# First stage of a latent-attention transformer: inverse deviations behind the projections, shifts as extra columns

**Profiler page.** How to read it: one execution, slowest core, us unless ns; L and a number is a source line. 1 busy time by engine, 2 the same in 40 slices (tenths; PEclk the granted TensorE clock), 3 DMA queues, 4 the chain that set the end, 5 groups by cost and what they waited for, 6 DMA issues and landing times.

```text
span 972.1 us, 19442 instructions
## 1 busy us (share of the span) xinstructions
PE 931.8 (96%) x6866; PEld 868.9 (89%) x6866; DVE 707.8 (73%) x1134; ACT 534.5 (55%) x914; POOL 306.1 (31%) x272
## 2 busy tenths in 40 slices
PE   5988989899999999999979999999999999999996
PEld 5977557799999999988969999999999878999996
DVE  3998679779888777898886698655555774485764
ACT  3465655566665444555634566654444762574644
POOL 1952020128886011120051188740110000430012
PEclk9799989999999999999979999999999998899999
DMA  8856185167888777789647976556556423255421
GB/s 333 301 199 219 44 236 172 49 239 237 301 275 270 278 288 269 246 295 331 233 105 179 288 273 214 188 180 192 175 178 202 133 92 105 87 174 195 152 87 44
DMA packets 57268, 195.90 MB, mean 202 GB/s; under 512 B 6407, under 2 KB 10007, under 8 KB 56952
## 3 DMA queue, kind: packets, MB, share of 16 engines
q1 hardware_dynamic: 55528, 192.66, 59.4%
q0 software_dynamic: 1680, 2.44, 1.1%
HBM read 192.59 MB, written 1.44 MB: 200 GB/s over the span
## 4 chain that ended last, share of the span: by engine, by line
PE 82%; DVE 12%; issue 3%; ACT 2%; DMA 1%; POOL 0%; SPq 0%; DVEq 0%; ACTq 0%
PE bank L534 24%; PE bank L535 24%; PE bank L536 23%; DVE w_lo L1568 2%; DVE ada_raw L1575 1%; DVE products L1670 1%; PE bank L632 1%; PE bank L923 1%; PE bank L949 1%; DVE ada_raw L1670 1%; DMA x<-x_in 1%; PE bank L798 1%; DVE ada_more L1670 1%; PE bank L877 1%; DVE ada_raw L1583 1%
## 5 line engine op out<-in xcount | busy, mean ns | idle before, releaser
L1568 DVE TENSOR_TENSOR w_lo<-raw,w_hi 128x1024 fp32r<-128x1024 f32 (+1 forms) x261 | 338.2, 1297 | 92.6 <-ACT w_hi L1142 89.6
L1142 ACT ACTIVATE w_hi<-raw 128x1024 fp32r<-128x1024 f32 (+1 forms) x261 | 272.5, 1045 | 175.8 <-PE bank L536 167.3
L534 PE MATMUL bank<-act_hi,w_hi 128*128 128x258 f32 (+1 forms) x872 | 249.0, 286 | 0.0
L535 PE MATMUL bank<-act_lo,w_hi 128*128 128x258 f32 (+1 forms) x872 | 246.7, 283 | 0.0
L536 PE MATMUL bank<-act_hi,w_lo 128*128 128x258 f32 (+1 forms) x872 | 246.5, 283 | 0.0
L534 PEld LDWEIGHTS bank<-act_hi,w_hi 128*128 128x128 f32 x872 | 166.0, 190 | 2.4 <-issue 1.9
L535 PEld LDWEIGHTS bank<-act_lo,w_hi 128*128 128x128 f32 x872 | 166.1, 190 | 0.1
L536 PEld LDWEIGHTS bank<-act_hi,w_lo 128*128 128x128 f32 x872 | 166.2, 191 | 0.0
L534 PE MATMUL bank<-hid_hi,w_hi 128*128 128x256 f32 x512 | 143.9, 281 | 0.0
L535 PE MATMUL bank<-hid_lo,w_hi 128*128 128x256 f32 x512 | 143.9, 281 | 0.0
L536 PE MATMUL bank<-hid_hi,w_lo 128*128 128x256 f32 x512 | 143.9, 281 | 0.0
(11 more groups left out here) (353 smaller groups left out, 1809.8 us busy)
## 6 DMA issues: line engine op xcount, KB each, us to landing
raw<-weights SPq DMA_DIRECT2D x247, 512.0 KB, 3.9
ada_raw<-ada SPq DMA_DIRECT2D x88, 512.0 KB, 5.0
raw<-weights SPq DMA_DIRECT2D x14, 384.0 KB, 4.3
ada_more<-ada SPq DMA_DIRECT2D x8, 512.0 KB, 5.9
bias<-bias_by_distance SPq DMA_DIRECT2D x8, 256.0 KB, 6.8
x<-x_in SPq DMA_DIRECT2D x1, 1024.0 KB, 7.4
ctx<-ctx_in SPq DMA_DIRECT2D x1, 1024.0 KB, 9.4
out<-result SPq DMA_DIRECT2D x4, 256.0 KB, 2.7
```

Source lines behind the costliest of these rows:

```text
L534: pe.matmul(dst, w[0], a[0], start=start, stop=False)
L535: pe.matmul(dst, w[0], a[1], start=False, stop=False)
L1142: act.activation(w_hi[:, slot, 0:width_of(c)], raw[:, slot, 0:width_of(c)], ACT.Copy).then_inc(weight_hi, 1)
L1568: dve.tensor_tensor(w_lo[:, slot, 0:w], raw[:, slot, 0:w], w_hi[:, slot, 0:w].bitcast(fp32), ALU.subtract).then_inc(weight_lo, 1)
```

**Old kernel.**

- median of 3 runs: 971.33 us
- the profiled execution's own time: 973.88 us
- its span: 972.1 us
- mean granted TensorE clock: 0.97
- busy: PE / DVE / ACT / POOL: 931.8 / 707.8 / 534.5 / 306.1 us
- TensorE weight loads busy: 868.9 us
- DMA: 195.90 MB, mean 202 GB/s

**Computes.**

```python
def rmsnorm(x, g):
    y = x * lax.rsqrt(jnp.mean(x * x, axis=-1, keepdims=True) + EPS)
    return y * g

def modulate(x, g, shift, scale):
    return rmsnorm(x, g) * (1.0 + scale) + shift

# first layer, x: [256, 1024] tokens, y = ctx: [256, 1024]
m_lat = silu(c) @ ada_w[0] + ada_b[0]       # shifts, scales and gates of x
m_ctx = silu(c_ctx) @ ada_w[0] + ada_b[0]   # those of ctx
h_lat = modulate(x, norm_mix_g[0], sh_m, sc_m)
h_ctx = modulate(y, norm_mix_g[0], csh_m, csc_m)
cq   = rmsnorm(h_lat @ wq_a, q_a_norm)      # 384 columns
kv_a = h @ wkv_a                            # 256 + 64 columns, h_lat and h_ctx
ckv, k_pe = kv_a[..., :256], kv_a[..., 256:]
# ... attention, MLP, a gMLP layer, and two more layers follow
```

**Modification.** The input tiles are multiplied by their gain only. The inverse deviations are applied to the projections' results, as they leave the banks. The shifts are two more columns of the input tile: groups 0 to 2 are two columns wider, and for groups 3 to 5 three products of two columns each go into free columns of bank 2. They are added to the results as a bias for each row. The squares are added up in halving steps, on VectorE for x and on GpSimd for ctx, and one product for each replaces eight. The squares of ctx are made by ScalarE instead of VectorE; GpSimd no longer normalises tiles.

```diff
@@ -45,6 +45,7 @@
 GATE0, SHIFT1, SCALE1, GATE1, SCALE2, SHIFT2, GATE2, SHIFT3, SCALE3, GATE3 = range(ADA_MODS)
 ADA_EARLY = 24
 ACT_ROW = S + 16
+IN_ROW = 2 * S + 16
 
 
 STAGES = [
@@ -202,11 +203,10 @@
 
         with ExitStack() as mla:
             with ExitStack() as first:
-                in_f32 = sb("mla_in", [P, 2, SC], fp32, first)
-                in_hi = sb("mla_in_hi", [P, 2, SC], fp32r, first)
-                in_lo = sb("mla_in_lo", [P, 2, SC], fp32r, first)
+                in_f32 = sb("mla_in", [P, 2, IN_ROW], fp32, first)
+                in_hi = sb("mla_in_hi", [P, 2, IN_ROW], fp32r, first)
+                in_lo = sb("mla_in_lo", [P, 2, IN_ROW], fp32r, first)
                 ada_more = sb("ada_more", [P, 4, CW], fp32, first)
-                unused = sb("products", [P, CW], fp32, first)
             kn_hi = sb("kn_hi", [P, H, SC], fp32r, mla)
             v_mla = sb("v_mla", [P, 4, H * P], fp32, mla)
             with ExitStack() as first:
@@ -317,6 +317,8 @@
         ident = const[:, 0:P]
         qn_hi, qn_lo = act_hi[:, :, 0:S], act_lo[:, :, 0:S]
         qr, kpe = pt_mla[:, 0], pt_mla[:, 1, 0:2, :].rearrange("p a b -> p (a b)")
+        unused = pt_mla[:, 1].rearrange("p a b -> p (a b)")
+        low_rank_f, low_rank_shift = tile_f32[:, 0:3, :], small[:, 80:90]
         logit_mla = (scaled[:].rearrange("p a b -> p (a b)")[:, 0:SC], std[:])
         mods_flat = mods[:].rearrange("p m k -> p (m k)")
         rope = p_mla[:].rearrange("p a b -> p (a b)")[:, S:2 * S + P + S]
...
@@ -625,12 +628,10 @@
                                              start=part.tensor is square_sum, stop=part.tensor is not square_sum)
                 last.then_inc(sums_ready, 1)
 
-            def token_squares(at_bank, done, source):
-
-                for k in range(KT):
-                    pe.wait_ge(done, k + 1)
-                    last = pe.matmul(bank[at_bank][:, 0:S], mean[:], source[:, k, :], start=k == 0, stop=k == KT - 1)
-                last.then_inc(sums_ready, 1)
+            def token_squares(at_bank, done, value, source):
+
+                pe.wait_ge(done, value)
+                pe.matmul(bank[at_bank][:, 0:S], mean[:], source, start=True, stop=True).then_inc(sums_ready, 1)
 
             def first_scale(k):
 
@@ -646,19 +647,32 @@
 
                 pe.wait_ge(weight_lo, k + 1)
                 pe.wait_ge(in_lo_done, k + 1)
+                def part(tok):
+                    return in_hi[:, k % 2, tok], in_lo[:, k % 2, tok]
+
                 for g in range(6):
-                    tok = slice(CTX, SC) if g < 3 else slice(0, SC)
-                    last = split_product(bank[g][:, 0:S if g < 3 else SC], weight(k, g * P, P),
-                                         (in_hi[:, k % 2, tok], in_lo[:, k % 2, tok]), k == 0, k == KT - 1)
+                    if g < 3:
+                        last = split_product(bank[g][:, 0:S + 2], weight(k, g * P, P), part(slice(CTX, SC + 2)),
+                                             k == 0, k == KT - 1 and g < 2)
+                    else:
+                        if k == 0 and g == 4:
+                            pe.wait_ge(std_ready, 2)
+                        last = split_product(bank[g][:, 0:SC], weight(k, g * P, P), part(slice(0, SC)),
+                                             k == 0, k == KT - 1)
+                    if g == 2:
+                        for n in range(3):
+                            c0 = S + 16 + 2 * n
+                            last = split_product(bank[2][:, c0:c0 + 2], weight(k, (3 + n) * P, P),
+                                                 part(slice(SC, SC + 2)), False, k == KT - 1 and n == 2)
                     if k == KT - 1 or g == 5:
                         last.then_inc(matmul_steps, 1)
 
             pe.wait_ge(setup, MEAN)
-            token_squares(0, squared, sq)
-            token_squares(1, ctx_squared, sq_ctx)
             pe.wait_ge(silu_ready, 2)
             first_scale(0)
+            token_squares(4, x_summed, 1, square_sum[:])
             first_scale(1)
+            token_squares(5, ctx_summed, 3, sq_ctx[:, 0, :])
             first_scale(2)
             for k in range(KT):
                 if k + 3 < KT:
@@ -1221,36 +1235,45 @@
             act.wait_ge(x_in_sem, 16)
             for k in range(KT):
                 act.activation(sq[:, k, :], x[:, k, :], ACT.Square).then_inc(squared, 1)
+            act.wait_ge(ctx_in_sem, 16)
+            for k in range(KT):
+                act.activation(sq_ctx[:, k, :], ctx[:, k, :], ACT.Square).then_inc(ctx_squared, 1)
             act.wait_ge(setup, IDS)
-            root(std[:, CTX:SC], bank[0][:, 0:S], 1, sums_ready, 1, std_ready)
-            root(std[:, 0:CTX], bank[1][:, 0:CTX], 1, sums_ready, 2, std_ready)
-            convert(0)
             for k in range(KT):
                 act.wait_ge(gained, k + 1)
-                act.wait_ge(shift_used, k + 1)
                 if k >= 2:
                     act.wait_ge(in_lo_done, k - 1)
-                act.wait_ge(x_normed, 2 * k + 1)
-                act.activation(in_f32[:, k % 2, CTX:SC], sq[:, k, :], ACT.Identity, scale=mod_in[:, KT + k, 0:1],
-                               bias=mod_in[:, k, 0:1])
-                act.wait_ge(x_normed, 2 * k + 2)
-                act.activation(in_f32[:, k % 2, 0:CTX], ctx[:, k, :], ACT.Identity, scale=mod_in[:, KT + k, 1:2],
-                               bias=mod_in[:, k, 1:2]).then_inc(in_src, 1)
+                act.activation(in_f32[:, k % 2, CTX:SC], x[:, k, :], ACT.Copy, scale=mod_in[:, KT + k, 0:1])
+                act.activation(in_f32[:, k % 2, 0:CTX], ctx[:, k, :], ACT.Copy, scale=mod_in[:, KT + k, 1:2])
+                act.wait_ge(shift_used, k + 1)
+                act.activation(in_f32[:, k % 2, SC:SC + 2], mod_in[:, k, :], ACT.Copy).then_inc(in_src, 1)
                 act.wait_ge(in_src, k + 1)
                 if k >= 2:
                     act.wait_ge(matmul_steps, after_chunk[k - 2])
-                act.activation(in_hi[:, k % 2, :], in_f32[:, k % 2, :], ACT.Copy).then_inc(in_hi_done, 1)
+                act.activation(in_hi[:, k % 2, 0:SC + 2], in_f32[:, k % 2, 0:SC + 2], ACT.Copy).then_inc(in_hi_done, 1)
+                if k == 0:
+                    convert(0)
                 convert(k + 1)
+                if k == 0:
+                    root(std[:, CTX:SC], bank[4][:, 0:S], 1, sums_ready, 1, std_ready)
+                    root(std[:, 0:CTX], bank[5][:, 0:CTX], 1, sums_ready, 2, std_ready)
             convert(9)
+            for g in range(3):
+                act.wait_ge(first_scaled, g + 1)
+                act.activation(sq[:, g, :], low_rank_f[:, g, :], ACT.Square)
+                act.activation(cq_hi[:, g, :], low_rank_f[:, g, :], ACT.Copy,
+                               scale=V("q_a_norm", g, 1)).then_inc(cq_high, 1)
+            act.wait_ge(evacuated, 3)
+            for n in range(2):
+                act.wait_ge(first_scaled, 4 + n)
+                act.activation(ckv[:, n, CTX:SC], in_f32[:, n, CTX:SC], ACT.Identity,
+                               bias=low_rank_shift[:, 4 + 2 * n:5 + 2 * n])
+                act.activation(ckv[:, n, 0:CTX], in_f32[:, n, 0:CTX], ACT.Identity,
+                               bias=low_rank_shift[:, 5 + 2 * n:6 + 2 * n]).then_inc(evacuated, 1)
+            act.wait_ge(first_scaled, 6)
+            act.activation(kpe[:], sq_lora[:, 2, :], ACT.Copy, scale=V("k_g_rope"))
+            act.activation(sq_lora[:, 2, :], sq_lora[:, 2, :], ACT.Square).then_inc(evacuated, 1)
             convert(10)
-            for g in range(3):
-                act.wait_ge(matmul_steps, after_group[g])
-                act.activation(sq[:, g, :], bank[g][:, 0:S], ACT.Square)
-                act.activation(cq_hi[:, g, :], bank[g][:, 0:S], ACT.Copy, scale=V("q_a_norm", g, 1)).then_inc(cq_high, 1)
-            act.wait_ge(evacuated, 3)
-            evacuate("mla_in", 3, ckv[:, 0, :], width=SC, bank_=3)
-            evacuate("mla_in", 4, ckv[:, 1, :], width=SC, bank_=4)
-            evacuate("mla_in", 5, kpe[:], scale=V("k_g_rope"), width=SC, square=sq_lora[:, 2, :], bank_=5)
             convert(11)
             for i in range(6):
                 for g in (2 * i, 2 * i + 1):
@@ -1666,7 +1689,7 @@
                 o = 2 * k + 1
                 dve.wait_ge(first_in[o % 8], 16 * (o // 8 + 1))
                 dve.wait_ge(*((shift_used, k) if k else (silu_row_ready, 2)))
-                for row, dst, s_ in ((silu_row, unused[:], 0), (silu_ctx, first_ada(o), 1)):
+                for row, dst, s_ in ((silu_row, unused, 0), (silu_ctx, first_ada(o), 1)):
                     ins = dve.tensor_tensor_reduce(dst, first_ada(o), row[:], 1.0, V("ada_b0", k, 1), ALU.mult, ALU.add,
                                                    mod_in[:, k, s_:s_ + 1])
                 ins.then_inc(shift_used, 1)
@@ -1681,24 +1704,45 @@
             then(dve.scalar_tensor_tensor(gain[:, 0, :], V("ada_b0", KT, KT), 1.0, V("norm_mix_g", 0, KT),
```

(63 more changed lines are left out.)

**Outcome.** The kernel now needs 1.4% more time.

| | before | after |
|---|---|---|
| median | 972.52 us (6 runs, 970.02 to 976.5) | 983.93 us (6 runs, 980.47 to 993.48) |
| ratio | | 1.0136, 95% interval 1.0087 to 1.0185 |
| profiled execution: its time, its span | 973.88, 972.1 us | 993.28, 991.5 us |
| busy: PE / DVE / ACT / POOL | 931.8 / 707.8 / 534.5 / 306.1 us | 944.5 / 699.9 / 537.5 / 278.8 us |

The kernel became slower by 11.4 us, where 3.0 were forecast. GpSimd and VectorE have less to do and TensorE 12.7 us more. The profiled execution is among the longest of the six; a second trace of the same kernel stands among the experiments. Medians here are of all runs of a kernel and ratios of the fast ones, which matters where the kernel before has columns added: two of its ten runs are slow (993.05 and 994.66 us).

The account below looks back on a forecast made before the run. TensorE and VectorE were taken to share the first stage's limit. +1.0 us at the eighth pass and +2.7 us behind it make +3.7 us, less 0.7 us: 974.3 us, range 969.0 to 979.0.

Parts of the forecast that it names:

- TensorE becomes the limit, and a faster VectorE wins 3.2 us at most, beside an earlier start: First stage: faster VectorE and halved GpSimd work win at most 3.2 us; an earlier first pass brings the win to 4.0.
- A two-column product costs 0.115 us, so 1.03 us per pass at full clock: First stage: nine added products per pass cost TensorE 1.03 us, 6.2 us over six passes.
- The discount of 0.7 us: Taken off the sum of +3.7 us, because two-column fp32r products may cost less than the rows' fp32 ones.
- The first pass starts near 27 us instead of 30.89, because GpSimd's halving adds hold a scale product back: Start of first stage: no wait for deviations and normalised inputs, but adds delay the third scale product; about 4 us won.
- Only the first pass runs at half clock; six passes cost 1.03 us more each: First stage: added products cost 2.0 us in the half-clock first pass and 6.2 us over six passes, 8.2 together.
- the forecast's sum: Start of the eighth pass: 62.7 - 4.0 + 8.2 = 66.9 us, +1.0 us against before.
- The query projection follows late behind VectorE's queue, which costs about 2.7 us: After the eighth pass: low parts end about 3 us after the last projection; later waits absorb part, leaving +2.7 us.
- The strongest way to the faster side: First stage: half-price products and early clock win about 5 us, 2 us of wait felt: 968.5 us; over 0.3% faster: 0.2.

**Why the prediction was wrong, and what the loss is made of.**

The main cause: the change adds nine two-column products to each of the eight passes of the first stage, and these both lengthen TensorE's queue and take its clock down to 1.2 GHz in several passes. With them left out of seven passes, and all the rest of the change kept, the kernel took 971.97 us (ratio to the kernel before 0.9986, 0.9959 to 1.0013) instead of 983.93. Put alone into the kernel before, they made it slower by 0.85% (ratio 1.0085, 1.0058 to 1.0111), about 8 us. Nine products of 240 columns in their place, which take TensorE as long, cost less: ratio 1.006 (1.0033 to 1.0087), where the changed kernel on the same chip had 1.0177 (1.0125 to 1.0229).

Point by point:

- *TensorE becomes the limit, and a faster VectorE wins 3.2 us at most, beside an earlier start.* Right. With the columns left out of passes 1 to 7, TensorE takes 4.95 us a pass without a gap, and the eighth pass came only 5.4 us earlier than before: 2.2 by the earlier first pass, 3.2 by the faster ones.
- *A two-column product costs 0.115 us, so 1.03 us per pass at full clock.* Right. A pass with a scale product (16 two-column instructions for one tile of the scale matrix) takes 5.97 us at full clock instead of 4.94, and 4.17 without one. The discount of 0.7 us, for two-column products in fp32r that might be cheaper than those in fp32, was not there.
- *The first pass starts near 27 us instead of 30.89, because GpSimd's halving adds hold a scale product back.* Half right: 29.0, and for another reason. The adds ended at 20.3 us, before TensorE came to the product that needs them, at 21.4. The scale products ahead of it ran at the low clock from the first (3.4 to 3.6 us each, 1.84 at full clock), as the dense square products that come first in the kernel before were gone; with these put back into the changed kernel, two scale products took 3.63 us from 18.43, though the clock fell again behind them and the first pass still started at 29.8. In the changed kernel they run one behind the other from 13.7 us on, and four of them took 13.8 us where 7.4 would do at full clock.
- *Only the first pass runs at half clock; six passes cost 1.03 us more each.* This is the step that failed. It carried the kernel before's clock over to passes with more narrow work, and put a longer low level at nothing. The trace of the kernel before had shown such a fall: during four scale products in a row, 64 two-column instructions, the granted clock was 0.79 from 20 to 25 us and 0.50 from 25 to 30. In the profiled execution, passes 1 to 3 and part of pass 4 ran low (11.1 us for the first and for the second, instead of 6.0); the eighth started at 81.0 us where the forecast had 66.9. In another trace of the same kernel parts of passes 1, 3 and 5 ran low, and the eighth started at 72.1. With products of 240 columns in the place of the narrow ones, so the same length of queue, only the first pass ran low and the eighth started at 68.4: within 1 us of the forecast's sum, if that is moved by the late first pass (29.3 for 27).
- *The query projection follows late behind VectorE's queue, which costs about 2.7 us.* The wait is there, and its size came out by luck. From the start of the eighth pass to the query projection are 5.8 us instead of 3.2. Of these 2.5 us, 1.0 is the eighth pass's own nine columns, which the sum had left out (it counted those of seven passes), and 1.4 the wait for the low parts, which had been put at about 3 less what later waits absorb. They absorbed nothing up to the rotation of the queries: from the eighth pass to there the kernel without columns in passes 1 to 7 takes 31.7 us, and the kernel before 28.8.
- *The strongest way to the faster side* asked for a cheap narrow product and an early clock. Neither came.

In medians: the wide products in the narrow ones' place take 979.68 us, 7.7 above the kernel without the columns, which ran on another chip (by the ratios to the kernel before it is 7.2). That is the time of nine more products a pass: from the first pass to the eighth are 39.2 us instead of 31.7 without them. The narrow ones take 983.93 and, in another measurement, beside the wide ones on the same chip, 990.16. So 4 to 10 us are due to their being narrow.

What stays open: not all of that last part lies in the first stage. In the first trace of the changed kernel most of it does: the query projection comes 17.7 us late and the end 19.4. In the second trace of the changed kernel the first square sum behind the attention stage comes 8.5 us late, and the end 13.6. The rest is lost past 550 us: the last product of the gMLP's output starts 8.8 us late (559.7 against 550.9), the last of the second MLP 15.2 (749.5 against 734.3). Between them TensorE waits 3.6 us for a low part of its input, and two weight transfers take 9.8 and 12.3 us. The first trace shows a like wait (3.9 us), and so do those of the changed kernel with its columns at the end of each pass (4.1) and with its squares summed by eight products (3.3). The traces of the kernel before, of the one without the columns, and of the kernel before with columns show none, and the one with wide products 0.8 us. Whether the changed kernel brings this about, or only the moment at which it comes by, no run here tells.

The Trainium skill, "TensorE: Matmul & The Clock Gate", Part 1, says that the throttled state is the default and that a hardware block sets the clock by how busy TensorE has been. The trace agrees with the default: the first products, at 13.7 us, ran at 1.2 GHz (3.55 us for 16 instructions that take 1.84 at full clock). For the rest it shows that busy time alone didn't decide: TensorE had an unbroken queue from 29 to 59 us and stayed low, and with products of 240 columns in the narrow ones' place, over as long a queue, it was at full clock from the end of the first pass on.

**What to carry to other kernels.**

A matrix product with few moving columns isn't nearly free: here it took as long as one of 256 columns, and it also put the clock at risk for the wide products around it. When a change replaces elementwise work by narrow products, count them at the price of a product of 256 columns, and look whether a stage that already has narrow ones (here the scale products) can bear more. Work taken off VectorE and GpSimd won nothing measurable where TensorE's own pass was only 7% shorter than VectorE's (4.94 and 5.34 us); and work put ahead of a hand-over in VectorE's queue made TensorE wait 1.4 us where it had not waited.

**What the runs showed of the hardware.**

- A product of 2 columns with a fresh 128 x 128 weight took 0.11 to 0.115 us at 2.4 GHz and 0.21 us at 1.2 GHz, in fp32r as in each instruction of an fp32 product. One of 256 columns took 0.117 and 0.21 us. The Trainium skill, "TensorE: Matmul & The Clock Gate", section "LDWEIGHTS (loading the stationary operand)", gives the load as columns / 1.2 ns, which is 107 ns here as an estimate from that page. The row at full clock is close to it; at the low clock the measured step is twice as long.
- The clock fell while TensorE was busy without a gap, in each of the four profiled kernels with nine narrow products in every pass (with a scale product, 25 narrow instructions beside 18 wide ones). In the first stage it never fell after the first pass in the kernel without them or in the one with nine wide products instead.
- Whether a given pass runs low varies from run to run: the same kernel started its eighth pass at 81.0 and at 72.1 us.
- The granted clock of a stretch reads 1.00 until the first recorded change, even where the products run at 1.2 GHz: up to 59 us in the first trace of the changed kernel.
